# The last stage of a hybrid decoder layer: who splits the output weights, and in what pieces the second tile's last half is projected, summed and stored

## The edit

All six remaining weight blocks are subtracted on VectorE; GpSimd keeps only the addition for tile 0. ScalarE rounds four blocks in a row at the start of the stage (one before), then one, then the last; VectorE's subtractions follow the same order, and its gating of tile 0 now comes behind `take_gla(1)`. For tile 1 the second half (columns 512 to 1023) becomes two quarters of 256 columns, in all that follows: matmuls (every row block), residual, final scaling and store. The last quarter lies in PSUM bank 6, so the second transposition goes to bank 5. Statistics of tile 1 are taken in four quarters. The stores of tile 1, now three, are issued from SyncE's queue.

```diff
--- before.py
+++ after.py
@@ -1557,8 +1557,13 @@
     AHEAD = range(GLA_H, KC)
     BEHIND = range(GLA_H)
     W_ORDER = [*AHEAD, *BEHIND]
+    HALVES = slice(0, D // 2), slice(D // 2, D)
+    QUARTERS = [slice(q * D // 4, (q + 1) * D // 4) for q in range(4)]
+
+
+    DONE = [[*HALVES], [HALVES[0], *QUARTERS[2:]]]
+    PARTS = [[*HALVES], QUARTERS]
     EARLY = len(W_EARLY)
-    BY_DVE = 6
     with ExitStack() as ctx:
         sb = lambda n, s, d=F32: ctx.enter_context(nc.sbuf_tensor(n, s, d))
         sem = lambda n: ctx.enter_context(nc.semaphore(n))
@@ -1579,17 +1584,22 @@
         mixed = o_sb[:, :, :].rearrange("p h t -> p (h t)").rearrange("p (s c) -> p s c", s=TILES)
         eps = sb("eps", [P, 2])
         g_hi, g_lo = own_parts(x_hi), own_parts(x_lo)
-        stats = sb("stats", [P, TILES, 2, 6])
+        stats = sb("stats", [P, TILES, len(PARTS[1]), 6])
         mean_var = sb("mean_var", [P, TILES, 2])
         rstd = sb("rstd", [P, TILES])
         y = x_own
         gated = gate
         bank = ctx.enter_context(nc.psum_tensor("mix_bank", [P, 8, BANK], F32))
-        y_ps = lambda s, c: bank[:, 2 * s + c, :]
+        def y_ps(s, cols):
+
+            if cols == QUARTERS[3]:
+                return bank[:, 6, 0:D // 4]
+            return bank[:, 2 * s:2 * s + 2, :].rearrange("p c t -> p (c t)")[:, cols]
+
         o_bank = (bank[:, 5, :], bank[:, 7, :])
         st_ps = bank[:, 7, 0:PAIRS * DV]
-        turned_bank = (4, 6)
-        w_rounded, w_split = sem("wo_rounded"), [sem("wo_split_dve"), sem("wo_split_pool")]
+        turned_bank = (4, 5)
+        w_rounded, w_split = sem("wo_rounded"), sem("wo_split")
         consts_set = sem("consts_set")
         o_even, o_ready, st_ready, st_done = sem("o_even"), sem("o_ready"), sem("st_ready"), sem("st_done")
         squared, mean_ln, rms_done, refined, o_read = (sem(n) for n in ("squared", "mean_ln", "rms_done", "rms_refined", "o_read"))
@@ -1598,7 +1608,6 @@
             sem(n) for n in ("y_ready", "y_read", "stats_done", "aggregated", "var_ln", "rstd_done", "dev_refined", "scaled",
                              "weighted", "shifted", "final", "out_stored"))
         block = ctx.enter_context(nc.Block())
-        HALVES = slice(0, D // 2), slice(D // 2, D)
 
         def split_weights(engine, k):
 
@@ -1608,12 +1617,15 @@
         def head_rows(h):
             return slice(h % 2 * DK, h % 2 * DK + DK)
 
+        @block.sync
+        def _(sp):
+            for c, cols in enumerate(DONE[1]):
+                sp.wait_ge(final, c + 1)
+                sp.dma_start(out[1, :, cols], y[:, 1, cols]).then_inc(out_stored, 16)
+            sp.wait_ge(out_stored, 16 * (1 + len(DONE[1])))
+
         @block.gpsimd
         def _(pool):
-            for n in range(BY_DVE, KC):
-                pool.wait_ge(w_rounded, n - EARLY + 1)
-                k = W_ORDER[n]
-                split_weights(nc.gpsimd, k).then_inc(w_split[1], 1)
             pool.wait_ge(scaled, 1)
             nc.gpsimd.tensor_tensor(y[:, 0, :], y[:, 0, :], ln_c[:, :], ALU.add).then_inc(shifted, 1)
 
@@ -1644,14 +1656,13 @@
                 act.wait_ge(var_ln, s + 1)
                 nc.scalar.activation(rstd[:, s:s + 1], rstd[:, s:s + 1], ACT.Exp, scale=-0.5).then_inc(rstd_done, 1)
 
-            round_w(EARLY, EARLY + 1)
+            round_w(EARLY, 6)
             act.wait_ge(consts_set, 2)
             root_mean_square(0)
-            round_w(EARLY + 1, 4)
+            round_w(6, 7)
             root_mean_square(1)
-            round_w(4, 5)
+            round_w(7, KC)
             round_gated(0)
-            round_w(5, KC)
             round_gated(1)
             deviation(0)
 
@@ -1661,10 +1672,6 @@
             deviation(1)
             act.wait_ge(shifted, 1)
             act.dma_start(out[0], y[:, 0, :]).then_inc(out_stored, 16)
-            for half in range(2):
-                act.wait_ge(final, half + 1)
-                act.dma_start(out[1, :, HALVES[half]], y[:, 1, HALVES[half]]).then_inc(out_stored, 16)
-            act.wait_ge(out_stored, 48)
 
         @block.vector
         def _(dve):
@@ -1682,7 +1689,7 @@
                 for n in range(first, end):
                     dve.wait_ge(w_rounded, n - EARLY + 1)
                     k = W_ORDER[n]
-                    split_weights(nc.vector, k).then_inc(w_split[0], 1)
+                    split_weights(nc.vector, k).then_inc(w_split, 1)
 
             def refine(n, step, counter, root, value, scale, addend):
 
@@ -1717,16 +1724,19 @@
 
             def residual(s, c):
                 dve.wait_ge(y_ready, 2 * s + c + 1)
-                cols = HALVES[c]
-                nc.vector.scalar_tensor_tensor(y[:, s, cols], x_own[:, s, cols], ALPHA, y_ps(s, c), ALU.mult, ALU.add
+                cols = DONE[s][c]
+                nc.vector.scalar_tensor_tensor(y[:, s, cols], x_own[:, s, cols], ALPHA, y_ps(s, cols), ALU.mult, ALU.add
                                                ).then_inc(y_read, 1)
                 dve.wait_ge(y_read, 2 * s + c + 1)
-                nc.vector.bn_stats(stats[:, s, c, :], y[:, s, cols]).then_inc(stats_done, 1)
+                for n, part in enumerate(PARTS[s]):
+                    if cols.start <= part.start < cols.stop:
+                        nc.vector.bn_stats(stats[:, s, n, :], y[:, s, part]).then_inc(stats_done, 1)
 
             def weight(s):
 
-                dve.wait_ge(stats_done, 2 * s + 2)
-                nc.vector.bn_aggr(mean_var[:, s, :], stats[:, s].rearrange("p c k -> p (c k)")).then_inc(aggregated, 1)
+                parts = len(PARTS[s])
+                dve.wait_ge(stats_done, parts + s * len(PARTS[0]))
+                nc.vector.bn_aggr(mean_var[:, s, :], stats[:, s, 0:parts].rearrange("p c k -> p (c k)")).then_inc(aggregated, 1)
                 dve.wait_ge(aggregated, s + 1)
                 nc.vector.scalar_tensor_tensor(y[:, s, :], y[:, s, :], mean_var[:, s, 0:1], ln_w[:, :], ALU.subtract, ALU.mult
                                                ).then_inc(weighted, 1)
@@ -1734,25 +1744,24 @@
                 refine(1, s, dev_refined, rstd[:, s:s + 1], mean_var[:, s, 1:2], 1.0, LN_EPS)
 
             update_state()
-            split_w(EARLY, EARLY + 1)
+            split_w(EARLY, 6)
             take_gla(0)
-            split_w(EARLY + 1, 4)
+            split_w(6, 7)
+            take_gla(1)
             gating(0)
-            take_gla(1)
-            split_w(4, 5)
+            split_w(7, KC)
             lower_part(0)
             gating(1)
-            split_w(5, BY_DVE)
             lower_part(1)
             residual(0, 0)
             residual(0, 1)
             weight(0)
-            residual(1, 0)
-            residual(1, 1)
+            for c in range(len(DONE[1])):
+                residual(1, c)
             weight(1)
-            for half in range(2):
-                nc.vector.scalar_tensor_tensor(y[:, 1, HALVES[half]], y[:, 1, HALVES[half]], rstd[:, 1:2], ln_c[:, HALVES[half]],
-                                               ALU.mult, ALU.add).then_inc(final, 1)
+            for cols in DONE[1]:
+                nc.vector.scalar_tensor_tensor(y[:, 1, cols], y[:, 1, cols], rstd[:, 1:2], ln_c[:, cols], ALU.mult, ALU.add
+                                               ).then_inc(final, 1)
 
         @block.tensor
         def _(pe):
@@ -1785,30 +1794,31 @@
                     last = nc.tensor.transpose(bank[:, turned_bank[s], c * P:(c + 1) * P], mixed[:, s, c * P:(c + 1) * P], ident[:])
                 last.then_inc(mt_ready, 1)
 
-            def project(s, c, k):
+            def project(s, cols, k):
                 n = W_ORDER.index(k)
-                if s == 0 and c == 0 and n >= EARLY:
-                    pe.wait_ge(w_split[n >= BY_DVE], (n - BY_DVE if n >= BY_DVE else n - EARLY) + 1)
-                ops = three_passes(g_hi[:, s, k, :], g_lo[:, s, k, :], *(w[:, HALVES[c]] for w in w_parts(k)))
+                if s == 0 and cols.start == 0 and n >= EARLY:
+                    pe.wait_ge(w_split, n - EARLY + 1)
+                ops = three_passes(g_hi[:, s, k, :], g_lo[:, s, k, :], *(w[:, cols] for w in w_parts(k)))
                 for i, (g, w) in enumerate(ops):
-                    last = nc.tensor.matmul(y_ps(s, c), g, w, start=(n == 0 and i == 0), stop=(n == KC - 1 and i == 2))
+                    last = nc.tensor.matmul(y_ps(s, cols), g, w, start=(n == 0 and i == 0), stop=(n == KC - 1 and i == 2),
+                                            skip_group_check=True)
                 if n == KC - 1:
                     last.then_inc(y_ready, 1)
 
             add_to_state()
             for n, k in enumerate(AHEAD):
                 for s in range(TILES):
-                    for c in range(2):
-                        project(s, c, k)
+                    for cols in DONE[s]:
+                        project(s, cols, k)
                     if n == 0:
                         attend(s)
                 if 1 <= n <= TILES:
```

(4 more changed lines are left out.)

## What the kernel has to compute

```python
def _layer(x, mem, w_in, w_a2, b_a, gla_nw, w_mkv, w_out, ln_g, ln_b):
    ...
    o_gla = o_gla * lax.rsqrt(jnp.mean(jnp.square(o_gla), axis=-1, keepdims=True) + RMS_EPS) * gla_nw
    ...
    mix = jnp.concatenate([o_gla * jax.nn.silu(gg.astype(jnp.float32)),      # 512 columns
                           o_sb * jax.nn.silu(sg.astype(jnp.float32)),       # 256
                           o_mem * jax.nn.silu(mg.astype(jnp.float32))], axis=-1).astype(x.dtype)   # 256
    y = mix @ w_out                                                          # (2048, 1024) @ (1024, 1024)
    return _layer_norm(ALPHA * x + y, ln_g, ln_b)
```

## Baseline

| what (profiled execution, slowest core) | value |
|---|---|
| time of the profiled execution; span of its slowest core | 415.92 us; 414.2 us |
| spans of the 8 cores | 407.3 to 414.2 us |
| last stage, from its first matmul to the end | 374.29 to 414.2 us |
| granted TensorE clock while the last stage has matmuls | 1.00 |
| TensorE busy in 374.20:391.50, 391.50:397.45, 397.45:406.80 | 17.10 of 17.30, 4.88 of 5.95, 9.27 of 9.35 us |
| ScalarE rounding of one weight block, 128x1024 (L1624) | 1.05 us each |
| VectorE subtraction of one block (L1606), at 375.50, 383.09, 389.99, 392.38 | 1.22, 1.22, 1.22, 2.76 us |
| VectorE lower part of the gated output, 128x512 (L1715), at 391.12, 395.07 | 0.68, 2.85 us |
| GpSimd subtraction of two blocks (L1606), from 391.46 | 5.92 us |
| GpSimd busy in 391.50:397.45 | 5.88 of 5.95 us |
| on the chain of waits behind the last matmul: residual, statistics, aggregate, mean and weight, four small steps, first output half | 0.70, 0.70, 0.22, 1.28, 0.5, 0.75 us |
| last output half ends; end of the span | 411.70; 414.2 us |

### One profiled run, no edit

The page is one execution under the profiler, slowest core; times in us unless marked ns, Lnnn a source line. Parts: engine busy times, 40 slices in busy tenths (PEclk is TensorE's granted clock), DMA queues, the critical chain, the costliest instruction groups (busy, mean ns, idle before and its releaser), DMA issues. The chain is left out here.

```text
span 414.2 us, 7066 instructions; the slowest of 8 cores (407.3 to 414.2 us)
## 1 busy us (share of the span) xinstructions
PE 374.9 (91%) x2836; PEld 358.8 (87%) x2836; DVE 288.1 (70%) x460; ACT 214.3 (52%) x376; POOL 95.5 (23%) x89
## 2 busy tenths in 40 slices
PE   3999987997899999999999999998579989998982
PEld 3989986987899999999999999997569888985861
DVE  3579975554987767786768769995138999613686
ACT  4387787623655454554545454654266865413601
POOL 8700000005500000000000004766115876000132
PEclk9999999599999999999999999999869999999998
DMA  7888720005011020202020113232691657300002
GB/s 205 229 286 268 265 85 0 2 2 203 2 53 51 5 99 2 103 2 101 2 104 0 26 78 103 103 118 86 192 320 54 270 195 248 159 0 2 0 0 101
DMA packets 7105, 42.66 MB, mean 103 GB/s; under 512 B 913, under 2 KB 1186, under 8 KB 2594
## 3 DMA queue, kind: packets, MB, share of 16 engines
q1 hardware_dynamic: 6642, 41.18, 29.1%
q10 hardware_dynamic: 432, 1.05, 0.6%
HBM read 41.18 MB, written 1.05 MB: 102 GB/s over the span
## 5 line engine op out<-in xcount | busy, mean ns | idle before, releaser
L842 ACT ACTIVATE beta<-zs 128x512 f32<-128x512 f32 x32 | 19.1, 598 | 58.8 <-PE zs L1074 53.2
L962 DVE TENSOR_TENSOR_SCAN prod<-keep,carry 128x256 f32<-128x256 f32 x56 | 43.1, 811 | 0.0
L972 DVE TENSOR_TENSOR wT_lo<-tb,wT_hi 128x512 fp32r<-128x512 f32 x32 | 22.1, 689 | 30.2 <-ACT wT_hi L871 29.7
L871 ACT ACTIVATE wT_hi<-tb 128x512 fp32r<-128x512 f32 x32 | 19.1, 598 | 34.8 <-PE tb L1084 34.6
L822 POOL TENSOR_TENSOR x_lo<-x_raw,x_hi 128x2048 fp32r<-128x2048 f32 x1 | 4.6, 4603 | 137.7 <-ACT x_hi L882 137.7
L1472 PE MATMUL mt<-kd_hi,x_hi 128*128 128x256 f32 x112 | 31.7, 283 | 4.2 <-DVE kd_lo L1363 4.2
L1058 PE MATMUL k_ps<-wvka_hi,x_hi 128*128 128x272 f32 x112 | 33.4, 298 | 0.9 <-PEq L91 0.9
L1058 PE MATMUL k_ps<-wvka_lo,x_hi 128*128 128x272 f32 x112 | 32.4, 289 | 0.0
L1058 PE MATMUL k_ps<-wvka_hi,x_lo 128*128 128x272 f32 x112 | 32.3, 288 | 0.0
L1058 PE MATMUL kt_ps<-x_hi,wk_hi 128*128 128x256 f32 x112 | 32.1, 287 | 0.0
L1058 PE MATMUL v_ps<-wvka_hi,x_hi 128*128 128x256 f32 x112 | 32.0, 286 | 0.0
(11 more groups left out here) (328 smaller groups left out, 1342.7 us busy)
## 6 DMA issues: line engine op xcount, KB each, us to landing
x_raw<-in_xT SPq DMA_DIRECT2D x7, 1024.0 KB, 4.8
x_raw<-in_x_pre SPq DMA_DIRECT2D x7, 1024.0 KB, 5.7
x_raw<-in_w_gate SPq DMA_DIRECT2D x4, 1024.0 KB, 4.7
wo_raw<-in_w_out SPq DMA_DIRECT2D x4, 1024.0 KB, 11.2
x_raw<-in_w_vka SPq DMA_DIRECT2D x2, 1056.0 KB, 7.6
x_raw<-in_x_gk SPq DMA_DIRECT2D x4, 512.0 KB, 6.2
x_raw<-in_w_own SPq DMA_DIRECT2D x2, 1024.0 KB, 8.8
x_raw<-in_w_gv SPq DMA_DIRECT2D x2, 1024.0 KB, 6.1
```

What stands on the lines that cost most here:

```text
L842: nc.scalar.activation(beta[:, s], z, ACT.Sigmoid, scale=SCALE)
L871: nc.scalar.activation(wT[0][:, n % 2], tb[:, :].rearrange("p (i t q) -> p i t q", i=2, t=TILES), ACT.Copy).then_inc(wt_rounded, 1)
L962: last = nc.vector.tensor_tensor_scan(prod[:, s, t, 0:OWN][:, ::-1], k, k, 1.0 if j == 0 else before[:, t, :], ALU.mult, ALU.bypass)
L972: nc.vector.tensor_tensor(wT[1][:, n % 2], tb[:, :].rearrange("p (i t q) -> p i t q", i=2, t=TILES), wT[0][:, n % 2].bitcast(F32), ALU.sub ...
```

## Expected

The prediction took the stage as bound by TensorE, busy in nearly all of it. Its terms, -1.4 + 0.2 - 0.55 + 0.1 = -1.65 us, with stores at zero, took 416.17 us to 414.5 us, range 413.5 to 416.0.

## Timing with the edit

Change in run time: -0.4%.

The kernel took 415.8 us before the change (median of 20 runs) and 414.42 us after it (median of 20). The ratio is 0.996, with a 95% interval of 0.9944 to 0.9976: faster, by 1.0 to 2.3 us (the bounds times 415.8), and within 2%. The forecast was 414.5 us, with a range of 413.5 to 416.0, and the measured time lies in it.

The account below looks back on a forecast made before the run.

Parts of the forecast that it names:

- the two waits: TensorE in the last stage, waiting for subtractions by VectorE and by GpSimd: both go, 0.67 + 0.74 = 1.4 us saved.
- 24 more matmuls for the quarters: TensorE, tile 1: two matmuls of 256 columns take 0.24 us against 0.23 for one of 512; about 0.2 us added.
- this residual would still wait for TensorE: Tile 1's last residual on VectorE: taken to follow the last matmul, with no size of its own.
- Shorter residual and statistics: After the last matmul: 0.69 us each on 512 columns, estimated 0.4 each on 256; about 0.55 us saved.
- One more scaling: Final scaling of tile 1: stays whole on the path and gains one fixed cost, about 0.1 us.
- The stores: End of kernel: three issues of about 0.4 us replace two, last piece half as large; zero, give or take 0.3 us.
- its schedule had room: VectorE in the last stage: four blocks subtracted by about 380.5, last by about 390; TensorE wants the first at about 394.
- The fear that the early run of subtractions would delay the GLA work: Strongest counter-case, on VectorE: this delay or later-ending small stores eat the gain; about 416.8 us, 0.6 us longer; no separate chance.
- One reading: VectorE: gating of tile 0 and scaling of tile 1 both ended near 388 before, so lower parts come as early or earlier.

Follow-up runs that it names:

- the quarters alone: Kernel before plus only tile 1's quarters, statistics in quarters and SyncE stores; weights handled as before, two blocks on GpSimd: stage 37.28 to 37.33 us, whole 415.54 us.
- the old order with VectorE alone: Kernel before with only the last two blocks' subtractions moved from GpSimd to VectorE; rounding order and halves kept: stage 35.91 to 35.96 us, whole 414.03 us.

## Afterwards

### Why the prediction was right, and which of its terms were off

**What made the kernel faster.** In the last stage TensorE waited twice for weight blocks, and the change took away both waits. With the weight part of the change alone (everything rounded early, subtracted on VectorE, no quarters) the stage shrank from 37.47 us (mean of 8 cores) to 35.81; with the quarters alone it shrank by 0.16 us. The full change gives 35.72. So nearly all of the gain in the stage is the two waits. On top of the weight part the quarters are worth 0.09 us in the stage and about 0.1 us behind it. The whole times can't show that: the median was 414.03 us with the weight part alone and 414.42 us with the full change.

**Why there were waits.** The prediction put most of the gain on these two waits, and rightly. It noted that one VectorE subtraction took 2.76 us beside GpSimd and 1.22 alone, but took the two waits as given. The runs show the mechanism. VectorE and GpSimd each stood still while the other ran a subtraction with both inputs in SBUF. The times of the kernel before fit this: GpSimd's first block is done at 394.02, VectorE's block ends 1.12 us later, at 395.14; GpSimd's second block is on record from 394.02 but ends at 397.37, its own 2.36 us behind 395.0 (2.36 us is what a block takes it alone); VectorE's next subtraction ends at 397.92, 0.55 behind that. VectorE work with one of its inputs in PSUM was not touched (0.74 us beside GpSimd, 0.75 without). Four runs bear it out: with GpSimd unused but the old, late rounding, the stage was 35.93 us; with GpSimd used early, 35.82; with GpSimd used as late as before but nothing beside it, its two blocks took 4.76 us in place of 5.92 and the stage 36.12 to 36.21; and with both kept as they were (the quarters alone) both waits were there. Late rounding by itself gives 0.12 us of the 1.66 and GpSimd's own speed 0.3 to 0.4; the rest needed the two engines to run at the same time.

The Trainium skill's page "SBUF — State Buffer", section "🔬 SBUF: two separate sides", says that VectorE and GpSimd share a pair of ports as an exclusive lock, held for a whole instruction, and counts a VectorE operation with two SBUF inputs among those that need it when GpSimd reads SBUF. In this the trace agrees: VectorE's subtractions ended 1.12 and 0.55 us after GpSimd's, close to the 1.22 and 0.69 us that they take alone, and the operation with one of its two tensors in PSUM was not slowed (0.74 and 0.75 us). The Trainium skill's page "GPSIMD Engine Reference", section "4.1 Engine selection", puts GpSimd at about half VectorE's speed for elementwise operations with two inputs; here a block took 2.36 us against 1.22, so the trace agrees.

**The terms of the sum, one by one.** The main step, that the two waits go, held; several sizes did not, and one small step missed.

- The two waits, forecast at 1.4 us: 1.65 measured, by the start of the last residual (30.87 us into the stage with the weight part alone, 32.52 before as the mean of 8 cores). This term was mis-sized. It counted the distance between two starts less the usual 0.23 us, 0.67 and 0.74, but the matmul behind a waiting one starts 0.34 us after it and not 0.23. That is 0.11 us for each wait, 1.63 in all.
- 24 more matmuls for the quarters, forecast at 0.2 us: 0.2 when the waits stayed, 0.26 on top of the weight part. Of the 0.26, TensorE's own share is about 0.15: its last matmul ends that much later. The other 0.11 is VectorE's, which comes to the last residual 0.14 us after the last matmul ends, where it came 0.04 us after it before. The prediction took it that this residual would still wait for TensorE, and that step missed: with the smaller pieces VectorE works without a pause from the last residual of tile 0 to the end, so its own work sets when the last residual starts.
- Shorter residual and statistics, forecast at -0.55 us: -0.56 (1.46 to 0.90).
- One more scaling, forecast at +0.1 us, without a row to show it: 0.13 for the scaling, and 0.06 for the aggregate, which has 24 values to take in and was left out.
- The stores, forecast at zero give or take 0.3: -0.12 us, from the end of the last scaling to the end of the span (2.544 to 2.426, means of 8 cores). Three stores with a small last one end slightly sooner; whether the size or the other queue does that wasn't tried apart.

Together: -1.65 + 0.26 - 0.56 + 0.19 - 0.12 = -1.88 us. From the first matmul to the end it was 40.01 us before (means of 8 cores, 37.47 + 2.54) and 38.15 after (35.72 on the undisturbed cores, and 2.43), which is 1.86 less. The forecast was -1.65. The whole time's ratio of 0.996 (0.9944 to 0.9976) means 1.0 to 2.3 us of 415.8, which holds both. That the forecast meets the median of 414.42 us within 0.1 us is luck: it started from 416.17 us, the median of three runs, where twenty runs gave 415.8, and the medians differ by 1.4 us, not by 1.65.

**Where VectorE was given more work.** The prediction said that its schedule had room: four blocks subtracted by 380.5, the last by about 390, wanted from 394. The trace shows 380.3 and 390.2, and the first of the blocks 0 to 3 is taken up at 394.1. The fear that the early run of subtractions would delay the GLA work didn't come true: the steps that scale tile 0 start 7.54 us into the stage before and after. One reading was wrong: the gating of tile 0 and the scaling of tile 1 were said to have both ended near 388 before, but they ended at 388.8 and 390.1. The conclusion drawn from it, that the lower parts of the gated output come as early or earlier, came true: they start at 390.09 and 392.98, where they started at 391.12 and 395.07.

### What to carry to other kernels

Before a slow engine is blamed for a wait, look at what the engine beside it takes for the same instruction alone: 2.76 us for a 1.22 us subtraction was the sign that VectorE and GpSimd blocked each other, and either moving the work to VectorE or moving it to an earlier time, when VectorE was idle or had an input in PSUM, was enough. Count a TensorE wait with its restart (0.11 us here), and read a change of 0.4% from the length of its stage on all cores, where it stood out by 1.7 us with a scatter of 0.1, since the whole time scatters by more than it is worth. Cutting the last piece in two pays only for what follows the last matmul: 0.56 us came back, and 0.26 for the smaller matmuls and VectorE's lag behind them and 0.19 for fixed costs went out again. VectorE has no pause left at the end of the changed kernel, so what it does there, and no longer the last matmul, sets the end.

### What the runs showed of the hardware that was not expected

VectorE beside GpSimd did not run at a shared rate but waited: a subtraction of 0.69 us took 2.85 because a GpSimd instruction of 2.36 us stood in between, itself held up by 1.0 us. The same subtraction ended 0.55 us behind GpSimd's whether the two overlapped for 2.3 us, as there, or for 0.5 us, as with the new order and GpSimd still in use; at a shared rate the longer overlap would have left less to do.

In the profiled execution of the changed kernel two cores of eight, of different dies, needed 37.21 and 37.23 us for the stage where the others needed 35.72. On one of them (core 7) the windows of the stage read (columns: busy time and count of TensorE, its weight loads, VectorE, ScalarE and GpSimd, then granted clock, DMA share, GB/s):

```profile
371.90:376.90 5.00, 4.94 (x27) 3.43 (x28) 4.39 (x8) 3.89 (x4) 0.00 (x0) 1.00 0.01 3
376.90:380.90 4.00, 4.00 (x16) 3.14 (x15) 2.17 (x7) 2.60 (x11) 0.00 (x0) 0.57 0.00 0
380.90:403.00 22.10, 22.04 (x118) 18.51 (x118) 11.60 (x22) 5.01 (x16) 0.00 (x0) 1.00 0.00 1
```

The granted clock was 1.00 (2.4 GHz), then 0.57 over four microseconds, most of which it must have spent at 1.2 GHz, and then 1.00 again, though TensorE had been busy for 4.94 of the 5 us before. It cost 1.5 us, nearly as much as the change is worth. Of the seven kernels profiled, four (the kernel before among them) had no such fall in this stage on any of their 8 cores, the one with the quarters alone had it on 1 of 8, and the full change and the old order with VectorE alone had it on 2 of 8 each. It came with TensorE waits in the stage and without; what brings it on stays open.
